# A convolution laid between attention batches begins four batches later, and the load of the cached forget values goes behind its first input copies

### Which function is being tuned?

```python
def _conv_module(u_hist, conv_w, conv_b, ln_g, ln_b):       # causal, depthwise, width 31
    y = lax.conv_general_dilated(u_hist, conv_w[:, None, :], ..., feature_group_count=D_CONV) + conv_b
    mu = jnp.mean(y32, axis=-1, keepdims=True)              # over the 512 channels
    var = jnp.mean(jnp.square(y32 - mu), axis=-1, keepdims=True)
    y32 = (y32 - mu) * lax.rsqrt(var + EPS) * ln_g + ln_b
    return jax.nn.silu(y32)

def _attend(q, k, v, cum_q, cum_k, q_pos, k_pos):           # 8 heads of 64
    s = jnp.einsum('bqhd,bkhd->bhqk', q, k) * (HEAD_DIM ** -0.5)
    s = s + (cum_q[..., :, None] - cum_k[..., None, :])     # cum: running sum of log forget values
    s = jnp.where(k_pos[None, :] <= q_pos[:, None], s, NEG_INF)
    return jnp.einsum('bhqk,bkhd->bqhd', jax.nn.softmax(s, axis=-1), v)

def _sample_attention(q, k, v, logf, ck, cv, clf):          # decode streams, 1024 cached rows
    lf_all = jnp.concatenate([clf, logf], axis=1)
    cum = jnp.cumsum(lf_all, axis=1)
    ...

def _layer(x, c, past, ...):
    sh1, sc1, g1, sh2, sc2, g2 = _modulation(c, w_ada, b_ada)
    ...
    mix = jnp.concatenate([conv_out, attn], axis=-1) @ w_out
    x = x + g1 * mix
    h = _rmsnorm(x, norm2_g) * (1 + sc2) + sh2
    return x + g2 * ((jax.nn.silu(h @ w_gate) * (h @ w_up)) @ w_down)
```

### What was edited?

The start batches of the five conv chunks all move by four, and with them what is derived from them (`conv_end`, `ST`, `LN_R`, `LN_C`, and the load of the output weights behind chunk 4). The load of the cached forget values moves from ahead of the input copies to behind the first 16 of them. What consumes it (`n == 8` on TensorE, `n == 9` on ScalarE) and the first modulation group move two batches later; the other modulation groups, the decode units and the transposes keep their batches.

```diff
     RATE = [1, 2, 1, 1, 4]
-    C0 = [8, 44, 60, 92, 130]
+    C0 = [12, 48, 64, 96, 134]
@@
     UNIT = {18 + 15 * w: w for w in range(8)}
-    MODS = {9 + 8 * g: 8 + g for g in range(16)}
+    MODS = {(11 if g == 0 else 9 + 8 * g): 8 + g for g in range(16)}
@@ sync_program
         store_kv(16)
-        e.wait_ge(*at("qn", 16))
-        e.wait_ge(*at("xr", 16))
-        e.wait_ge(*at("h_hi", 16))
-        e.dma_start(out=clf, in_=I["clf"]).then_inc(*sig("clf", by=16))
         e.wait_ge(*at("v_ps", 16))
@@
             for c in range(4):
                 k = 4 * j + c
+                if k == 1:
+                    e.wait_ge(*at("qn", 16))
+                    e.wait_ge(*at("xr", 16))
+                    e.wait_ge(*at("h_hi", 16))
+                    e.dma_start(out=clf, in_=I["clf"]).then_inc(*sig("clf", by=16))
                 if k >= 5:
                     e.wait_ge(*at("cv", (k - 5) // 4, (k - 5) % 4))
@@ scalar_program
-            if n == 9:
+            if n == 11:
                 e.wait_ge(*at("s_pe.cache"))
@@ tensor_program
-            if n == 8:
+            if n == 10:
                 e.wait_ge(*at(*last))
                 e.wait_ge(*at("s_pool.post", 0))
```

### What does the profiler show before the change?

The page is one execution under the profiler, slowest core; times in us unless marked ns, Lnnn a source line. Parts: engine busy times, 40 slices in busy tenths (PEclk is TensorE's granted clock), DMA queues, the critical chain, the costliest instruction groups (busy, mean ns, idle before and its releaser), DMA issues.

```text
span 1158.5 us, 20882 instructions; the slowest of 8 cores (1150.0 to 1158.5 us)
## 1 busy us (share of the span) xinstructions
PE 980.6 (85%) x7400; PEld 496.2 (43%) x7400; DVE 413.1 (36%) x792; ACT 441.7 (38%) x779; POOL 189.4 (16%) x271
## 2 busy tenths in 40 slices
PE   0367778798687878795698979999999999999998
PEld 0223334354344344343355554444444444444453
DVE  2665565654234452425246652222222222111111
ACT  2145656555255776776725561111111111000000
POOL 2225354533422313131000000000000000000000
PEclk9989899999799889797999999999999999999999
DMA  8985423124776666460793212394222220422311
GB/s 276 302 239 138 110 91 92 64 74 66 119 140 126 125 118 140 83 91 6 192 265 130 83 73 37 55 161 95 37 37 37 37 37 1 172 99 90 131 55 55
DMA packets 59477, 123.96 MB, mean 107 GB/s; under 512 B 21104, under 2 KB 33904, under 8 KB 55280
## 3 DMA queue, kind: packets, MB, share of 16 engines
q1 hardware_dynamic: 51600, 82.15, 23.3%
q0 software_dynamic: 7200, 36.29, 18.4%
q10 hardware_dynamic: 576, 4.19, 1.2%
HBM read 122.98 MB, written 26.33 MB: 129 GB/s over the span
## 4 chain that ended last, share of the span: by engine, by line
PE 62%; ACT 14%; DVE 9%; issue 8%; DMA 2%; SPq 2%; POOL 2%; ACTq 1%; DVEq 0%; POOLq 0%
PE ps L1169 61%; ACT arena L732 3%; DVE arena L821 2%; ACT arena L636 2%; DVE arena L958 2%; ACT arena L672 1%; DMA arena<-xt 1%; ACT arena L618 1%; DMA arena<-arena 1%; ACT arena L681 1%; SPq L395 1%; ACT arena L656 1%; ACT arena L780 1%; DVE arena L1013 1%; POOL arena L455 1%
## 5 line engine op out<-in xcount | busy, mean ns | idle before, releaser
L1169 PE MATMUL ps<-arena 128*128 128x512 bf16 (+9 forms) x7064 | 961.2, 306 | 149.4 <-DVE arena L839 28.7
L1169 PEld LDWEIGHTS ps<-arena 128*128 128x128 bf16 (+3 forms) x7064 | 476.3, 105 | 626.7 <-issue 273.8
L732 ACT ACTIVATE arena<-ps 128x1024 bf16<-128x1024 f32 (+1 forms) x160 | 139.1, 893 | 81.3 <-PE ps L1169 79.6
L793 ACT ACTIVATE arena<-ps 128x512 f32<-128x512 f32 (+1 forms) x110 | 57.4, 522 | 250.1 <-PE ps L1169 249.3
L1142 DVE TENSOR_TENSOR arena<-ps,arena 128x512 bf16<-128x512 f32 (+1 forms) x110 | 63.6, 596 | 243.1 <-PE ps L1169 242.9
L1161 DVE SCALAR_TENSOR_TENSOR arena<-ps,arena 128x512 f32<-128x512 f32 x32 | 23.9, 750 | 127.7 <-PE ps L1169 119.2
L587 POOL DMA_DIRECT2D arena<-w_gu x11 | 5.8, 529 | 385.6 <-PE ps L1169 385.6
L636 ACT ACTIVATE arena<-arena 128x128 bf16<-128x128 f32 x112 | 46.1, 482 | 50.9 <-DVE arena L821 50.9
L821 DVE TENSOR_TENSOR arena<-arena 128x1024 f32<-128x1024 f32 (+1 forms) x34 | 44.6, 1313 | 47.3 <-ACT arena L629 47.3
L478 POOL TENSOR_TENSOR arena<-arena 128x512 f32<-128x512 f32 (+1 forms) x34 | 35.4, 1042 | 82.2 <-ACT arena L684 82.2
L828 DVE TENSOR_SCALAR arena<-arena 128x128 bf16<-128x128 f32 x112 | 36.0, 384 | 3.8 <-DVE arena L821 0.9
(11 more groups left out here) (112 smaller groups left out, 492.4 us busy)
## 6 DMA issues: line engine op xcount, KB each, us to landing
arena<-xt SPq DMA_DIRECT2D x32, 512.0 KB, 11.7
arena<-w_gu POOLq DMA_DIRECT2D x11, 1024.0 KB, 8.8
arena<-arena SPq DMA_DIRECT2D x256, 33.8 KB, 3.8
arena<-w_ada POOLq DMA_DIRECT2D x16, 512.0 KB, 7.0
x_scratch<-arena SPq DMA_DIRECT2D x16, 512.0 KB, 4.6
arena<-x_scratch SPq DMA_DIRECT2D x16, 512.0 KB, 6.5
yp<-arena SPq DMA_DIRECT2D x32, 256.0 KB, 2.1
arena<-w_ada ACTq DMA_DIRECT2D x4, 1024.0 KB, 15.8
```

What stands on the lines that cost most here:

```text
L732: e.activation(out=PT[n % 3][:, 0:w], in_=bank(pair(n), 1024)[:, 0:w], func=AF.Exp).then_inc(*sig("pt", n))
L793: e.activation(out=sil[k % 2][:, 0:n], in_=bank(bank_of("gate", f, ci))[:, 0:n], func=AF.Silu).then_inc(*sig("sil", f, ci))
L1169: return e.matmul(out=out, lhsT=lhsT, rhs=rhs, start=start, stop=stop, skip_group_check=True)
```

### How fast was the old version?

| | |
|---|---|
| time, median of 3 runs | 1161.27 us (1160.06 to 1212.47) |
| span of the profiled execution, slowest core (core 3) | 1158.5 us |
| spans of the 8 cores | 1150.0 to 1158.5 us |
| mean granted TensorE clock, die 0 / die 1 | 0.953 / 0.958 |
| TensorE busy | 980.6 us, 85% |
| VectorE / ScalarE / GpSimd busy | 36% / 38% / 16% |
| chain that ended last: TensorE / ScalarE / VectorE | 62% / 14% / 9% |
| attention stage, first batches to output projection | about 289 to 576 us |

### What was expected?

The prediction took TensorE, running attention batches in a fixed order, as the bound. It summed -3 - 1.5 - 4 + 1 + 3 = -4.5 us from 1161.3 to 1156.8 us, range 1149 to 1164.

### What happened to the run time?

The edit hardly moved the run time (+0.45%).

The changed kernel took 1164.92 us (median of 4 runs, 1163.33 to 1165.97) against 1160.66 us for the kernel before (median of 4, one more run than ahead of the prediction). The ratio of the runs is 1.0045, 95% interval 1.0026 to 1.0064: slower by 5.2 us (0.0045 x 1160.7), with an interval of 3.0 to 7.4 us: clear of the noise, but little. One of the four runs before took 1212.47 us in a slower state of the chip, and every ratio here is of runs without such ones.

A forecast was written before the change was run, and what follows sets the result against it.

The forecast's parts named there:

- later LayerNorm steps of chunks 1 to 4: VectorE blocks of 2.50 + 2.49 us leave the modulation adds of batches 97 and 129, where TensorE waits 2.75 and 8.23 us.
- -1.5, -4 and +1 us: LayerNorm moved four batches later: -1.5 at batch 97, -4 at 129, +1 at 65 for one more round trip.
- -3 at the start: Batch 8 start: the 5.74 us wait goes, but the later forget values hold batch 10; 1.5 to 5 us gained, say 3.
- +3 at batch 49: Chunk 0's LayerNorm block moves from 44 to 48, right ahead of batch 49's add and transposes: a new wait, +3 us.
- the landing of the load: Forget values go out some 9 us later, land in 5.6 us or more; GpSimd's chain ends at about 308 to 311 us.
- The wait of 5.74 us for the first copies: TensorE's idle time at batch 8 until 16 input copies land; batches 8 and 9, about 3 us of work, run in it.
- The late residual loads: Residual loads start some 5 us later against the output projection; six free banks should absorb that.
- The way to the other side that was named: Late forget values give back all of the start, batch 49 costs 8 us, late residual loads add some: about 1166 us.

### Why was the prediction wrong?

**The sign.** A time of 1156.8 us was forecast and 1164.92 us measured, outside the range and on the other side. The main cause of the slower kernel is the load of the cached forget values, issued behind the 16 input copies. With that load alone put ahead of them again, and all else of the change kept, the kernel took 1157.48 us at a ratio of 0.9966, against 1.0045 for the whole change: the one load costs some 9.2 us (the intervals leave 6 to 12) and turns a faster kernel into a slower one. It takes back more than the 7.2 us that starting chunk 0 of the conv later gives with the load early. The second cause is the later start of chunks 1 to 4, which alone costs 3.3 us. These three figures are differences along one chain of kernels, so they add up to 5.3 us by construction and do not check one another. That the forecast came close to the time of the kernel with the load early is a coincidence, as it had counted on 4.5 us of gain with the load late.

**Where the forecast missed most.** For the later LayerNorm steps of chunks 1 to 4 it had -1.5, -4 and +1 us, a gain of 4.5 us, and with only these chunks late the kernel lost 3.3 us: 7.8 us of the 9.7 between the forecast gain and the measured loss. For all the rest it had -3 at the start and +3 at batch 49, together nothing, and the measured rest is a loss of 1.9 us. So two steps failed: waits that go were booked as gains at their length, and the landing of the load was put too early. Part of the error at the start was made up behind it: from batch 41 to 49, where 3 us more were forecast, the changed kernel took 14.8 us in place of 16.1.

**The step that failed at the start: the landing of the load.** The prediction had the load go out some 9 us later, take 5.6 us "or more", GpSimd's chain end at 308 to 311 us, and TensorE reach its consumer near 307.5 us; 3 us of gain were booked. The issue was right, at 299.89 us on core 3. The landing took 11.5 us (8.9 to 12.3 us over the cores), the chain ended at 314.4 us, and TensorE was there at 305.0 us: a wait of 9.57 us (5.9 to 9.6 us) took the place of one of 5.74 us (4.8 to 7.1 us). TensorE came early because core 3 stood 1.8 us ahead of the other execution at batch 5, and because two batches without taps are somewhat shorter than thought. The 5.6 us were read at 291 us, before GpSimd had issued three loads of 512 KB, and on the core with the shortest landing (5.6 to 9.2 us over the cores); in the new place the load has those three and the 16 copies in front of it. The trace before had shown that place: on core 3 9.11 us for the last of the first copies and 10.2 and 12.5 us for the cache loads. The DMA engines moved 212 GB/s in the five microseconds ahead of the wait and 186 in its first five:

```profile
300.00:305.00 5.00, 4.07 (x45) 2.81 (x42) 1.52 (x5) 2.01 (x4) 0.00 (x0) 0.75 1.09 212
305.00:310.00 5.00, 0.00 (x0) 0.00 (x0) 0.75 (x2) 0.97 (x2) 0.00 (x0) 0.59 0.96 186
310.00:315.00 5.00, 0.46 (x1) 0.49 (x2) 0.00 (x0) 0.00 (x0) 1.86 (x8) 0.50 0.25 70
315.00:320.00 5.00, 4.94 (x46) 3.01 (x46) 0.76 (x4) 1.67 (x4) 0.43 (x1) 0.54 0.19 51
320.00:325.00 5.00, 3.93 (x51) 2.14 (x52) 1.14 (x4) 2.29 (x5) 0.15 (x1) 1.00 0.81 153
```

These are the stretches of core 3 in the changed kernel (busy us and count of TensorE, its weight loads, VectorE, ScalarE and GpSimd, then granted clock, DMA share, GB/s). The Trainium skill, "DMA: Bandwidth & Descriptors", section "Queues, rings and completion order", states that each DMA engine goes round the queues that have work and switches only at packet boundaries, while the descriptors within a ring are consumed in order; by that a load behind 16 copies of its own queue is served after these and shares the engines with GpSimd's queue. The trace agrees in direction: 11.6 us behind the copies and the three loads, 6.8 us ahead of both, in the medians of the cores. How much of the difference is the copies' and how much the three loads', no run separates.

**A tail of the long wait: the clock.** The same rows show the granted clock at 0.59 and 0.50 while TensorE stands idle, 0.54 in the five microseconds behind the wait, and 1.00 only from 320 us on. So the first five microseconds of work after the wait run mostly at the lower of the two levels (1.2 GHz, not 2.4). The Trainium skill, "TensorE: Matmul & The Clock Gate", section "What's actually happening", says that "the default state is throttled, and activity releases the throttle"; the trace agrees. The forecast had no term for it. It is not part of the 5.2 us, though, since core 3 of the kernel before pays the same behind its own wait:

```profile
310.00:315.00 5.00, 4.89 (x28) 2.79 (x28) 0.00 (x0) 0.53 (x3) 0.00 (x0) 0.54 0.65 167
315.00:320.00 5.00, 4.03 (x69) 2.49 (x66) 1.90 (x7) 2.61 (x4) 0.57 (x1) 1.00 0.61 102
```

**Right in place, wrong in sum: the LayerNorm steps four batches later.** The forecast said that VectorE's block of 5 us would leave batches 97 and 129, where TensorE waited 2.75 and 8.23 us, and would meet batch 49 instead, with -1.5, -4, +1 and +3 us. The waits came out about as said: 0.88 us at 97, 4.08 us at 129, a new 2.26 us at 49. The stretch behind that last wait, from batch 49 to 97, was 84.1 us with all chunks late against 80.8 us with chunk 0 early. But with only chunks 1 to 4 late, which has all the forecast gains and not the wait at 49, the kernel took 1165.13 us, ratio 1.0028, a loss of 3.3 us where these terms gave a gain of 4.5. The step that failed is taking the length of a wait that goes for the time that it gives.

**Where that gain went, first part: behind batch 97.** With late chunks, with or without the late load, the stretch from batch 85 to 97, in which the wait of 2.75 us went, took 18.4 us in place of 22.2. The next one, from 97 to 113, has the same 16 conv steps in all kernels and took 34.2 to 34.6 us with late chunks against 30.6 to 31.5 us with early ones. There TensorE waited for ScalarE's exponentials 5.0 to 6.0 us in all, against 3.8 or 3.9 (medians of the cores). So most of the 3.8 us came back one stretch later. Which of the LayerNorm operations of chunk 2 delays ScalarE there was not separated.

**Second part: a weight load that became late.** GpSimd's cast to bf16 of chunk 3 now holds it back at batch 111, the decode key load that used to run ahead goes out together with the value load and a modulation weight load (three loads of 512 KB within 1.8 us, for 5.4 us before, on core 2), and the last lands up to 12.1 us later. TensorE waited for it 2.1, 2.6 and 2.0 us at batch 121 on cores 1, 2 and 6 (also the cores with the longest spans, 1162.8 to 1164.4 us, where the others have 1148.8 to 1157.7 us). They took 32.0 to 32.4 us from batch 113 to 129, the others 27.6 to 28.1 us. The 4 us are more than the wait; the granted clock was lower behind it as well. From 510 to 520 us, core 2 (its wait ends at 512.74 us) and then core 3, which waited only 0.51 us:

```profile
510.00:515.00 5.00, 2.43 (x34) 1.11 (x30) 0.35 (x2) 1.24 (x2) 0.79 (x2) 0.67 0.61 90
515.00:520.00 5.00, 4.78 (x61) 2.44 (x58) 0.00 (x0) 3.44 (x4) 1.05 (x1) 0.65 0.80 125
```

```profile
510.00:515.00 5.00, 4.76 (x85) 2.71 (x86) 0.35 (x2) 3.86 (x5) 1.12 (x2) 1.00 0.50 73
515.00:520.00 5.00, 4.86 (x67) 2.82 (x64) 1.39 (x4) 2.61 (x4) 1.51 (x3) 1.00 0.43 65
```

From batch 113 to 129 the mean granted clock was 0.83 on the three cores and 0.93 to 0.95 on the others. With that load left out the same late kernel (chunks 1 to 4) ran at a ratio of 0.9995 in place of 1.0028: 3.8 us (the intervals leave 1 to 6). The metric is the slowest core, so a wait on three cores of eight can cost its full price. The load left out also takes its 512 KB off the DMA engines, so this is the price of the load and its wait together.

**Third part: the end of the attention.** From batch 129 to 161 every kernel with late chunks and its full swish took 45.9 to 46.4 us and every one with early chunks 43.3 us, 2.6 to 3.1 us less; the forecast said nothing on it. The block of chunk 3 used to run inside the wait of batch 129 and now runs behind it. That ScalarE counts there is shown: with the swish of chunk 3 cut to 8 columns the stretch fell by 5 us in either kernel. That the swish of chunk 3 makes the difference is refuted, as 2.9 us of it stayed. Some 1.4 us of the difference lie from batch 145 on, in every pair of a late and an early kernel, where no work of chunk 3 runs: this part goes with chunk 4, whose LayerNorm and swish now reach to batch 154. For the rest, VectorE's block of 5 us for chunk 3 with ScalarE's two functions before it is the candidate that was not tested, and it stays open.

**What the forecast had right.** The wait of 5.74 us for the first copies does go. With the load early, starting chunk 0 at batch 12 is worth 7.2 us (0.9966 against 1.0028 for the kernels that differ in it and in the batch of the consumer), after what batch 49 takes back. The late residual loads were mostly absorbed: from batch 161 to the end the medians are 583.2 and 583.8 us, though the three slow cores have 585. The way to the other side that was named, forget values that land beside the cache loads, is what happened; 8 us were feared at batch 49 and 2.26 us came.

### What carries over to other kernels?

When the order of two transfers is swapped, price the one put back by the landing times of what is in flight at its new place, not by its own old row, and follow it to its consumer: here 128 KB issued some 9 us later took 11.6 us to land instead of 6.8 (medians of the cores) and cost 9.2 us. A wait that goes in a statically ordered program is worth its length only if nothing useful ran under it; move the steps behind it in thought, on every engine, and see where they land. And look at the loads that a held-up engine would have issued ahead: with the slowest core as the metric, leaving out one such load, late on three cores of eight, gave 3.8 us.

### What did the hardware show that was not expected?

One load of 512 KB, the third within 1.8 us on core 2, landed between 9.0 and 12.1 us after its issue depending on the core, in the same execution; up to 2.6 us of it became wait. Idle time of TensorE comes with a tail: after 9.57 us of idleness the granted clock stayed at 0.54 of full in the next five microseconds with TensorE busy for 4.94 us of them, and on core 2 it was 0.67 and 0.65 in the ten microseconds around and behind a wait of 2.57 us. It does not follow every such wait: with chunks 1 to 4 late, core 0 waited 2.16 us at the same batch and its clock stayed at 1.00.
